# The last down projection with tokens on the rows: gated activations stationary, 512 weight columns moving

## What was changed

For the last feed-forward layer's down phases the operands of TensorE change places. The gated activations (a tile of 128 hidden features x 128 tokens) become stationary and 512 columns of the weight chunk move. A chunk is now 4 x 2 x 3 = 24 matmuls, 512 columns each. The result lies as rows of tokens, two PSUM banks for a group. The residual is turned into rows once, by 32 transposes ahead of the third and the fourth chunk of the first down phase, and ScalarE copies it to `rows_` (two copies of 128x2048). VectorE adds each group to `rows_` in one instruction of 128x1024, the last group in two of 128x512 (the last chunk does the first 128 tokens before the second 128). Five transfers store the result, three of them while later groups still run. The 32 transposes, eight copies and eight transfers at the end are gone.

```diff
--- before.py
+++ after.py
@@ -204,7 +204,7 @@
         metain = at("metain", [META, D], offset=hid_at + 16384)
         vin = at("vin", [V_ROWS, P], offset=hid_at + 24576)
         badain = at("badain", [96, P], offset=hid_at + 24576 + 512)
-        outb = at("outb", [P, 2, D], offset=hid_at)
+        rows_ = at("rows_", [P, 2, D], offset=proj_at)
 
         acc1 = at("acc1", [P, 8, GROUP], offset=proj_at)
         accg1 = at("accg1", [P, 2, GROUP], offset=proj_at + 28 * 4 * T)
@@ -330,7 +330,7 @@
         sel_turned = sem("sel_turned")
         fg_mm, fg_step, cq_t, cq_ready = sem("fg_mm"), sem("fg_step"), sem("cq_t"), sem("cq_ready")
         pooled, pmm, pm_val, pm_hi, pm_free = sem("pooled"), sem("pmm"), sem("pm_val"), sem("pm_hi"), sem("pm_free")
-        out_t, out_copied, out_done = sem("out_t"), sem("out_copied"), sem("out_done")
+        rows_t, rows_in, rows_half, rows_done, out_done = (sem(n) for n in ("rows_t", "rows_in", "rows_half", "rows_done", "out_done"))
 
 
         def rows(w, r0, r1):
@@ -576,6 +576,35 @@
             loop(pe, 1 if norm or within else p.iters if beside else 0, p.iters, body)
 
 
+        def token_products(pe, name, hi, lo, ready, after=None):
+            p = byname[name]
+
+            def body(it, after=None):
+                for j in range(p.per["S"]):
+                    g, c = divmod(j, p.cpg)
+                    if after and j in after:
+                        after[j]()
+                    if c == 0:
+                        pe.wait_ge(bank_free[g % 2], group_index(p, it, g))
+                    if ready(c) is not None:
+                        pe.wait_ge(*ready(c))
+                    pe.wait_ge(lo_ready, p.before["S"] + it * p.per["S"] + j + 1)
+                    final = name == "ffn3.down2" and j == p.per["S"] - 1
+                    for t, h in [(t, h) for h in range(2) for t in range(CK)] if final else [(t, h) for t in range(CK) for h in range(2)]:
+                        k = CK * c + t
+                        o = ps[:, 4 * (g % 2) + h, :]
+                        tokens = slice(META + P * h, META + P * h + P)
+                        pe.matmul(o, hi[:, k, tokens], w_hi[j % 2][:, t, :], start=(k == 0), stop=False)
+                        pe.matmul(o, lo[:, k, tokens], w_hi[j % 2][:, t, :], start=False, stop=False)
+                        mm = pe.matmul(o, hi[:, k, tokens], w_lo[j % 2][:, t, :], start=False, stop=(k == CK * p.cpg - 1))
+                        if final and h == 0 and t == CK - 1:
+                            mm.then_inc(rows_half, 1)
+                    mm.then_inc(chunk_done, 1)
+
+            if after:
+                body(0, after)
+            loop(pe, 1 if after else 0, p.iters, body)
+
         linked = {"dve": 0, "act": 0, "pool": 0}
 
         def link(eng, which, ins):
@@ -815,6 +844,41 @@
                 ins.then_inc(bank_free[g % 2], 1)
             return evac
 
+        def rows_pe(pe, h):
+
+            if h:
+                pe.wait_ge(rows_in, h)
+            else:
+                pe.wait_ge(bank_free[1], group_index(byname["ffn3.down0"], 0, 1))
+            for k in range(KT):
+                mm = pe.transpose(ps[:, 4 + k // 4, P * (k % 4):P * (k % 4) + P], res[:, k, META + P * h:META + P * h + P], ident)
+            mm.then_inc(rows_t, 1)
+
+        def rows_act(act, h):
+            act.wait_ge(rows_t, h + 1)
+            act.activation(rows_[:, h, :], ps[:, 4:8, :].rearrange("p b n -> p (b n)"), ACT.Copy).then_inc(rows_in, 1)
+
+        def row_add(dve, p, it, g):
+
+            group_done(dve, p, it, g)
+            dve.wait_ge(rows_in, 2)
+            n0 = GROUP * g + it * (GROUP * p.groups)
+            r = rows_[:, :, n0:n0 + GROUP] if isinstance(n0, int) else rows_[:, :, bass.ds(n0, GROUP)]
+            dve.scalar_tensor_tensor(out=r, in0=ps[:, 4 * (g % 2):4 * (g % 2) + 2, :], scalar=0.5, in1=r,
+                                     op0=ALU.mult, op1=ALU.add).then_inc(bank_free[g % 2], 1)
+
+        def row_last(dve, p, it, g):
+            if g < 3:
+                return row_add(dve, p, it, g)
+            for h in range(2):
+                if h == 0:
+                    dve.wait_ge(rows_half, 1)
+                else:
+                    group_done(dve, p, it, g)
+                r = rows_[:, h, GROUP * g:GROUP * g + GROUP]
+                dve.scalar_tensor_tensor(out=r, in0=ps[:, 4 + h, :], scalar=0.5, in1=r, op0=ALU.mult, op1=ALU.add).then_inc(
+                    (rows_done, bank_free[1])[h], 1)
+
         def with_squares(count, evac):
             def both(dve, p, it, g):
                 evac(dve, p, it, g)
@@ -856,6 +920,10 @@
             for i, groups in enumerate(PARTS):
                 cols = ffn_cols(f)
                 products(pe, f"{f}.up{i}", *((hid_hi, hid_lo) if f == "ffn3" else (act_hi, act_lo)), cols, counted(act_ready, ready0), norm if i == 0 else None)
+                if f == "ffn3":
+                    token_products(pe, f"{f}.down{i}", *hidden(f), counted(hid_ready, hid0(byname[f"{f}.up{i}"])),
+                                   {2: lambda: rows_pe(pe, 0), 3: lambda: rows_pe(pe, 1), 4: lambda: pe.wait_ge(rows_in, 2)} if i == 0 else None)
+                    continue
                 products(pe, f"{f}.down{i}", *hidden(f), cols, counted(hid_ready, hid0(byname[f"{f}.up{i}"])),
                          within={2: lambda: gate2_pe(pe), 4: lambda: gate2_read(pe)} if f == "ffn1" and i == 0 else None)
 
@@ -864,7 +932,8 @@
                 pending = run_phase(act, f"{f}.up{i}", split_hi, bind(act, gate_act), pending,
                                     ahead={5: lambda: root_act(act, norm)} if norm and i == 0 else None)
                 e = last if i == len(PARTS) - 1 else nothing
-                pending = run_phase(act, f"{f}.down{i}", split_hi, bind(act, e), pending)
+                pending = run_phase(act, f"{f}.down{i}", split_hi, bind(act, e), pending,
+                                    ahead={4: lambda: rows_act(act, 0), 5: lambda: rows_act(act, 1)} if f == "ffn3" and i == 0 else None)
             return pending
 
         def mean_root(dve, norm):
@@ -2276,11 +2345,15 @@
                 for i in range(len(PARTS)):
                     stream(sp, f"ffn3.up{i}")
                     stream(sp, f"ffn3.down{i}")
-                for n in range(8):
-                    h, g = divmod(n, 4)
-                    sp.wait_ge(out_copied, n + 1)
-                    sp.dma_start(out[0, P * h:P * h + P, GROUP * g:GROUP * g + GROUP], outb[:, h, GROUP * g:GROUP * g + GROUP]).then_inc(out_done, 16)
-                sp.wait_ge(out_done, 16 * 8)
+                last = byname["ffn3.down2"]
+                rows_out = out[0].rearrange("(h p) n -> p h n", p=P)
+                for g in range(3):
+                    sp.wait_ge(bank_free[g % 2], group_index(last, 0, g) + 1)
+                    sp.dma_start(rows_out[:, :, GROUP * g:GROUP * g + GROUP], rows_[:, :, GROUP * g:GROUP * g + GROUP]).then_inc(out_done, 16)
+                for h in range(2):
+                    sp.wait_ge(*((bank_free[1], group_index(last, 0, 3) + 1) if h else (rows_done, 1)))
+                    sp.dma_start(rows_out[:, h, 3 * GROUP:D], rows_[:, h, 3 * GROUP:D]).then_inc(out_done, 16)
+                sp.wait_ge(out_done, 16 * 5)
 
             @block.scalar
             def _(act):
@@ -2295,10 +2368,6 @@
                 pend = mix_act_all(act, pend)
                 pend = ffn_act(act, "ffn3", pend, nothing, "ffn2_2")
                 pend()
-                for n in range(8):
-                    h, g = divmod(n, 4)
-                    act.wait_ge(out_t, n + 1)
-                    act.activation(outb[:, h, GROUP * g:GROUP * g + GROUP], ps[:, n, :], ACT.Copy).then_inc(out_copied, 1)
 
             @block.vector
             def _(dve):
@@ -2318,7 +2387,7 @@
                                squares_next_dve(8, "ffn1_2", add_dve(("mod", 80))))
                 pend = ffn_dve(dve, "ffn2", pend, add_dve(("const", 0.5)), squares_next_dve(12, "mix_2", add_dve(("const", 0.5))), "ffn1_2")
                 pend = mix_dve_all(dve, pend)
-                pend = ffn_dve(dve, "ffn3", pend, add_dve(("const", 0.5)), add_dve(("const", 0.5)), "ffn2_2")
+                pend = ffn_dve(dve, "ffn3", pend, row_add, row_last, "ffn2_2")
                 pend()
 
             @block.tensor
@@ -2341,14 +2410,6 @@
                 mix_products(pe)
                 out_products(pe)
                 ffn_pe(pe, "ffn3", ACT0["ffn2_2"], "ffn2_2")
-                last = byname["ffn3.down2"]
-                for half in range(2):
-                    pe.wait_ge(bank_free[half], 1 + last.g1 // 2)
-                for n in range(8):
-                    h, g = divmod(n, 4)
-                    for m in range(4):
-                        mm = pe.transpose(ps[:, n, P * m:P * m + P], res[:, 4 * g + m, META + P * h:META + P * h + P], ident)
-                    mm.then_inc(out_t, 1)
 
             @block.gpsimd
             def _(pool):
```

## The program it belongs to

```python
def swiglu(x, w_gate, w_up, w_down):
    return (jax.nn.silu(x @ w_gate) * (x @ w_up)) @ w_down

# end of second_block; h is (1, 272, 2048), N_META is 16
        h = h + mix @ w_out[i]
        h = h + 0.5 * swiglu(rmsnorm(h, ffn2_norm[i]), ffn2_w_gate[i], ffn2_w_up[i], ffn2_w_down[i])
    return h[:, N_META:]
```

## Where the time went without the edit

| | |
|---|---|
| time, median of 3 runs (lowest to highest) | 3257.28 us (3255.41 to 3257.67) |
| profiled execution, span | 3260.9 us |
| PE (matmul) busy | 3106.2 us, 95% |
| PEld (weight load) busy | 3064.9 us, 94% |
| DVE busy | 1915.8 us, 59% |
| ACT busy | 1239.1 us, 38% |
| DMA | 631.89 MB, mean 194 GB/s |
| the chain that ended last | PE 81%, DVE 4%, ACT 1% |

### Profiler output for the unedited kernel

How to read it: one execution, slowest core, us unless ns; L and a number is a source line. 1 busy time by engine, 2 the same in 40 slices (tenths; PEclk the granted TensorE clock), 3 DMA queues, 4 the chain that set the end, 5 groups by cost and what they waited for, 6 DMA issues and landing times.

```text
span 3260.9 us, 57688 instructions
## 1 busy us (share of the span) xinstructions
PE 3106.2 (95%) x25306; PEld 3064.9 (94%) x25306; DVE 1915.8 (59%) x1825; ACT 1239.1 (38%) x1167; POOL 173.1 (5%) x179
## 2 busy tenths in 40 slices
PE   3399988899999999999999999999999999999999
PEld 2399978899999999999999999999999999999999
DVE  7999889676444444654444544555556544555454
ACT  2166643333333333433333333343334333333333
POOL 3344100000000000000000000000030000000000
PEclk7699989999999999999999999999999999999999
DMA  9776758676555555555555555568635555555553
GB/s 335 253 268 233 246 165 272 218 266 237 182 192 181 190 184 185 187 170 174 174 171 177 179 170 180 168 184 147 131 124 190 178 187 186 188 181 192 182 187 135
DMA packets 329137, 631.89 MB, mean 194 GB/s; under 512 B 22500, under 2 KB 24312, under 8 KB 328712
## 3 DMA queue, kind: packets, MB, share of 16 engines
q1 hardware_dynamic: 317944, 626.16, 59.7%
q10 hardware_dynamic: 11040, 3.51, 0.5%
HBM read 627.53 MB, written 2.10 MB: 193 GB/s over the span
## 4 chain that ended last, share of the span: by engine, by line
PE 81%; DVE 4%; issue 1%; ACT 1%; DMA 1%; DVEq 0%; ACTq 0%
PE ps L567 23%; PE ps L568 23%; PE ps L569 23%; PE ps L1908 2%; PE ps L1910 2%; PE ps L1909 2%; DVE w_lo L434 1%; PE ps L1945 1%; PE ps L1947 1%; PE ps L1946 1%; DVE accb L448 1%; DMA raw<-in_w_ffn_gate 0%; ACT w_hi L429 0%; PE ps L1847 0%; PE ps L1694 0%
## 5 line engine op out<-in xcount | busy, mean ns | idle before, releaser
L434 DVE TENSOR_TENSOR w_lo<-raw,w_hi 128x2048 fp32r<-128x2048 f32 x496 | 1141.3, 2301 | 1220.8 <-ACT w_hi L429 1220.6
L429 ACT ACTIVATE w_hi<-raw 128x2048 fp32r<-128x2048 f32 x496 | 950.2, 1916 | 1711.6 <-PE ps L569 1469.6
L567 PE MATMUL ps<-act_hi,w_hi 128*128 128x256 f32 (+1 forms) x4032 | 1146.9, 284 | 28.6 <-DVE act_lo L642 15.6
L568 PE MATMUL ps<-act_lo,w_hi 128*128 128x256 f32 (+1 forms) x4032 | 1145.0, 284 | 0.0
L569 PE MATMUL ps<-act_hi,w_lo 128*128 128x256 f32 (+1 forms) x4032 | 1143.1, 284 | 0.0
L567 PE MATMUL ps<-hid_hi,w_hi 128*128 128x256 f32 (+1 forms) x2816 | 795.7, 283 | 0.0
L568 PE MATMUL ps<-hid_lo,w_hi 128*128 128x256 f32 (+1 forms) x2816 | 795.4, 282 | 0.0
L569 PE MATMUL ps<-hid_hi,w_lo 128*128 128x256 f32 (+1 forms) x2816 | 794.3, 282 | 0.0
L567 PEld LDWEIGHTS ps<-act_hi,w_hi 128*128 128x128 f32 x4032 | 763.6, 189 | 31.1 <-issue 22.1
L568 PEld LDWEIGHTS ps<-act_lo,w_hi 128*128 128x128 f32 x4032 | 763.0, 189 | 0.0
L569 PEld LDWEIGHTS ps<-act_hi,w_lo 128*128 128x128 f32 x4032 | 762.4, 189 | 0.0
(11 more groups left out here) (356 smaller groups left out, 2461.6 us busy)
## 6 DMA issues: line engine op xcount, KB each, us to landing
raw<-in_w_ada SPq DMA_DIRECT2D x96, 1024.0 KB, 5.2
raw<-in_ffn_w_gate SPq DMA_DIRECT2D x88, 1024.0 KB, 5.2
raw<-in_ffn_w_up SPq DMA_DIRECT2D x88, 1024.0 KB, 5.2
raw<-in_ffn_w_down SPq DMA_DIRECT2D x88, 1024.0 KB, 5.2
raw<-in_w_in SPq DMA_DIRECT2D x64, 1024.0 KB, 6.4
raw<-in_w_ffn_gate SPq DMA_DIRECT2D x44, 1024.0 KB, 5.2
raw<-in_w_ffn_up SPq DMA_DIRECT2D x44, 1024.0 KB, 5.2
raw<-in_w_ffn_down SPq DMA_DIRECT2D x44, 1024.0 KB, 5.3
```

The lines of the kernel that those rows point to most:

```text
L429: act.activation(w_hi[b][:, :, :], raw[j % RING][:, :, :], ACT.Copy).then_inc(hi_ready, 1)
L434: dve.tensor_tensor(w_lo[b][:, :, :], raw[j % RING][:, :, :], w_hi[b][:, :, :].bitcast(F32), ALU.subtract).then_inc(lo_ready, 1)
L567: pe.matmul(o, whi, hi_, start=(k == 0 and not (shared and m % 2)), stop=False)
L568: pe.matmul(o, whi, lo_, start=False, stop=False)
```

## Measured

Change in run time: -0.19%.

The changed kernel takes 3252.23 us (median, 3248.49 to 3254.74) against 3257.70 us before in runs beside it: ratio 0.9981, 95% interval 0.9972 to 0.9989, about 5.5 us. The forecast was 13.4 us.

What follows compares the result with a forecast made beforehand. TensorE was taken to bound the kernel where the change acts, busy 40.00 of 40.00 us in the first down phase. Chunks 11.7 plus end 5.4 less transposes 3.7 gave 13.4 us gain, so 3244 us, range 3234 to 3256.

Steps and rivals of the forecast that it cites:

- The price of a wide matmul: Down-phase chunks: fixed 11 ns per weight load and matmul pair, paid half as often; 0.27 us a chunk, 11.7 us over 44.
- The rival named in the prediction: Down chunks: excess grows with streamed columns; 235 ns a matmul, 3255.5 us (250 ns, 3271 us); no chance of its own given.
- The end: After the last matmul: of 10.2 us, one add (about 0.8 us) and 3.9 us stay, so 5.4 us go.
- The transposes: The 32 transposes move from the end into the stream of matmuls and keep their 3.7 us there.
- The waits at the phase changes: Gating at each phase change may cost a few tenths of a us; no term in the sum.
- the range given: Whole kernel: 3234 to 3256 us around the likeliest time of 3244 us.
- the case held likeliest: Whole kernel: faster, chance 0.76, against 0.17 for within 0.2% and 0.07 for slower.

## Looking back

### Why the gain was less than half of the forecast

The kernel went from 3257.7 to 3252.2 us (ratio 0.9981, 0.9972 to 0.9989). The trace has 7.0 us. The whole of that comes from the end of the program, 6.9 us shorter, and most of it (4.8 us) from storing while TensorE still works, so that one small transfer is left behind the last add. With the change kept but all stores issued after the last add, as eight transfers, the ratio to the kernel before was 0.9997 (0.9987 to 1.0006). The swap of operands itself came out even: the 44 chunks (512 x 512 weights each, 48 matmuls before and 24 after) got 3.8 us faster, and turning the residual into rows in the middle of the stream took 3.4 us back.

**The price of a wide matmul: the step that failed, 7.9 us of the sum (11.7 forecast, 3.8 measured).** The prediction read 117.7 ns a matmul at 256 columns, saw 11 ns over the 106.7 ns of streaming at 2.4 GHz, and took these as a fixed cost of each pair of weight load and matmul, so that half as many pairs would save 0.27 us a chunk, 11.7 us in all. Measured were 5.56 us a chunk of 24 matmuls, 231.7 ns each: 18.3 ns over 213.3. Between 256 and 512 columns a column costs (231.7 - 117.65) / 256 = 0.445 ns instead of the 0.417 of 2.4 GHz, and on the line through these two only about 3.6 ns is left as fixed. The gain was 0.087 us a chunk. Cutting each product into two of 256 columns with the operands still swapped gave 5.69 us a chunk, and 5.65 in most of the first phase (118.5 and 117.7 ns a matmul), so it is the count of columns and not the swap that sets the price; with 118.5 ns the fixed part would be 5.3 ns.

The excess belongs to the fp32r operands. With both halves of the split as bf16, same instructions and same granted clock of 1.00, a matmul took 215.8 ns (5.18 us a chunk, whole kernel 3234.4 us, ratio 0.9933). The Trainium skill, "TensorE: Matmul & The Clock Gate", section "Wait — 56ns, not 53.3ns?", has N / 2.4 GHz and about 2.5 ns for back-to-back matmuls at full clock, 215.7 ns for 512 columns. The bf16 trace agrees, the fp32r traces (231.7 ns at 512 columns, 117.7 at 256) do not, and for this kernel the measurement decides. Zeros instead of weights streaming in two of three products left 5.56 us, so it is no matter of the streamed values. Halving the columns to load (134 ns a load in the records instead of 188) took off 1.3 of the 18.3 ns, so it is mainly not the load. Other engines and transfers don't explain it either. Near the end of each kernel there is a stretch in which nothing but TensorE works, and its pace is the usual one (the kernel before, then the changed one; busy time of PE, PEld, DVE, ACT and POOL, clock, share of the DMA engines, GB/s):

```profile
3245.00:3250.00 5.00, 5.00 (x45) 5.00 (x45) 0.00 (x0) 0.00 (x0) 0.00 (x0) 1.00 0.00 0
...
3243.00:3246.90 3.90, 3.90 (x18) 3.17 (x18) 0.00 (x0) 0.00 (x0) 0.00 (x0) 1.00 0.02 4
```

45 matmuls touch the 5 us of the first row, two or three of them only by an edge (each is recorded with 0.28 us), so one starts every 0.117 us or so, as with all engines at work. In the second row the starts are about 0.231 us apart. Which of the two operands costs the time, and what inside TensorE, or on its way to SBUF, makes a matmul with 4-byte operands about 7% slower (231.7 against 215.8 ns), was not tried and stays open.

**The rival named in the prediction was nearly right.** It said that the excess may grow with the columns, 235 ns a matmul, no gain in the chunks, 3255.5 us in all. Measured were 231.7 ns and 3252.2 us. The evidence was at hand in the trace of the kernel before, where chunks of 272 columns are 6.02 us apart:

```profile
1505.41 1.92 ACT L429 ACTIVATE w_hi<-raw 128x2048 fp32r<-128x2048 f32 x1 [4.10 <-PE ps L569]
1511.43 1.92 ACT L429 ACTIVATE w_hi<-raw 128x2048 fp32r<-128x2048 f32 x1 [4.10 <-PE ps L569]
```

From 256 to 272 columns (5.647 and 6.02 us for 48 matmuls) a matmul rose by 7.8 ns, where 16 columns at 2.4 GHz are 6.7. A fixed cost would have left 6.7. The prediction divided counts in a window instead of chunk periods, saw "11 to 12" twice and took it for constant.

**The end: right in kind, 1.5 us too small.** The prediction kept 3.9 us from the last copy to the end of the span as the price of a store and expected 5.4 us of gain. But those 3.9 us held the end of a queue of eight transfers, whose issue alone takes 4.49 us. With one transfer of 128x512 left, 2.56 us pass from the end of the last add (3250.44) to the end of the span (3253.0). By the Trainium skill, "DMA: Bandwidth & Descriptors", section "Anatomy of one DMA — SWDGE (gpsimd) path", a transfer has a fixed part of about 2.0 us, most of it until the write is confirmed. The last transfer here, from another queue than that section's, took 2.1 us from issue to landing with its data; no run here shows how these divide. 10.1 us from the last add's start became 3.25.

**The transposes: right.** The 32 transposes that moved from the end into the stream of matmuls were expected to keep their 3.7 us there. The two chunks with them take 7.28 instead of 5.56 us, and without them the stretch from the first down phase to the end was 3.3 us shorter.

**The waits at the phase changes: right.** Where a down phase begins, the gating was expected to cost a few tenths of a us. It cost 0.12 us in the second down phase and 0.21 in the third; in the first, 0.12 us showed only once the transposes were left out.

**The sum.** Expected -11.7 - 5.4 + 3.7 = -13.4; in the trace -3.8 - 6.9 + 3.4 + 0.3 = -7.0; timed -5.5. The time lay inside the range given, but the gain was 0.19%, and the case held likeliest was one of over 0.2%.

### What to carry to other kernels

Before halving the number of matmuls by doubling their columns, get the slope per column from two widths of the same data type in the trace, taken from chunk periods; only what is left at zero columns is saved, and here that was 3.6 ns of 117.7. Data turned on TensorE inside a TensorE-bound stream costs its full time, so the layout change has to earn it; here it cost 3.4 us and the chunks gave back 3.8. Storing results as they come, with only one small transfer behind the last instruction, was worth 4.8 us here, more than the swap of operands. Whether the kernel before, with each finished group transposed and stored early, would gain as much without the swap was not tried.

### What the hardware showed unexpectedly

- fp32r matmuls back to back at granted clock 1.00: 117.7 ns at 256 columns, 125.4 at 272 (6.02 us for 48), 231.7 at 512. bf16 at 512 columns: 215.8.
- The pace of fp32r matmuls is not even. In the kernel before, about ten of a chunk's 48 start some 113 ns apart and the others 118 to 119, also in the last chunk, where nothing but TensorE works. With operands swapped and 256 columns, a chunk took 5.65 us in most of the first phase and 5.69 in the later ones, where no such group appears. The cause is open.
- A bf16 weight load is recorded with 98 ns, one of fp32r with 188 ns, both for 128 columns, and one of fp32r with 134 ns for 64; with 512 columns moving all of them are shorter than the distance between matmuls.
- Eight stores of 256 KB issued one after another kept the end of the program 7.3 us from the first issue (3246.92 to 3254.2), one alone 2.5 us (3250.47 to 3253.0).
